# A ring of ten expert rows in place of twelve, and seven query weight blocks kept on the chip in place of three

### What is the reference?

```python
x = x + concat(rwkv_out, attn_out) @ w_out
x = x + PEER(rms_norm(x, norm_ffn_g))

def peer_block(t, w_q, key1, key2, down, up):
    q = (t @ w_q).reshape(T, PEER_HEADS, 2, PEER_HALF)
    s1 = einsum('thd,nd->thn', q[:, :, 0], key1)
    s2 = einsum('thd,nd->thn', q[:, :, 1], key2)
    v1, i1 = lax.top_k(s1, 16)
    v2, i2 = lax.top_k(s2, 16)
    ...
    best_s, pos = lax.top_k(cand_s, 16)
    expert = take_along_axis(cand_i, pos, axis=-1)
    gate = softmax(best_s, axis=-1)
    u = take(down, expert, axis=0)
    act = gelu(einsum('thed,td->the', u, t))
    vv = take(up, expert, axis=0)
    return einsum('the,thed->td', gate * act, vv)
```

### Which lines change?

The ring of expert rows has ten places (each 128 x 2048 floats) in place of twelve. Seven blocks of w_q stay on the chip in place of three (each 128 x 1024 floats). So the memory taken is the same. In each prompt tile 17 blocks are streamed in place of 21, and the once-only load has seven blocks in place of three. The tables of slots and all else are as before.

```diff
-RING = 12
+RING = 10
 DIAGS = 8
 VECTOR_CREDIT = 8
 WRING = 6
 W_BLOCKS = 24
-W_KEPT = (15, 19, 23)
+W_KEPT = (8, 11, 13, 15, 18, 20, 23)
```

### Where does the old version spend its time?

How to read it: one execution, slowest core, us unless ns; L and a number is a source line. 1 busy time by engine, 2 the same in 40 slices (tenths; PEclk the granted TensorE clock), 3 DMA queues, 4 the chain that set the end, 5 groups by cost and what they waited for, 6 DMA issues and landing times.

```text
span 3733.8 us, 42873 instructions
## 1 busy us (share of the span) xinstructions
PE 2952.8 (79%) x13812; PEld 1721.0 (46%) x13812; DVE 2821.9 (76%) x5855; ACT 1261.2 (34%) x3891; POOL 1550.2 (42%) x1323
## 2 busy tenths in 40 slices
PE   7999988777877787788778877878887778786646
PEld 4655646353544454445435453635363536452212
DVE  2121348879878987998798889888988898788775
ACT  2212123324332443344234323442434243323223
POOL 1333124433443444444344434443544344435554
PEclk9999998898989888988898889979987989898669
DMA  8323549999999999999999999999999999999998
GB/s 267 108 97 135 176 172 425 420 424 382 405 425 425 412 412 425 426 404 414 425 426 405 417 425 426 399 426 424 425 396 426 425 426 402 425 412 427 427 427 353
DMA packets 239126, 1409.33 MB, mean 377 GB/s; under 512 B 27427, under 2 KB 52771, under 8 KB 91430
## 3 DMA queue, kind: packets, MB, share of 16 engines
q0 software_dynamic: 170784, 1223.91, 78.6%
q1 hardware_dynamic: 57046, 164.97, 11.5%
q10 hardware_dynamic: 11072, 17.70, 1.4%
HBM read 1373.56 MB, written 34.17 MB: 377 GB/s over the span
## 4 chain that ended last, share of the span: by engine, by line
DVE 31%; PE 27%; DMA 16%; issue 6%; ACT 4%; POOL 2%; DVEq 0%; POOLq 0%; PEldq 0%
DVE ex_rows L1684 12%; DMA ex_rows<-experts,mx_expert 12%; PE mx_ps L1670 10%; DMA mx_xs<-w_q 4%; DVE mx_acc L1694 3%; PE mx_ps L1313 3%; PE mx_ps L1338 2%; PE mx_ps L1072 2%; POOL ex_rows L1629 2%; PE mx_ps L1084 2%; PE mx_ps L1037 1%; PE mx_ps L1075 1%; DVE mx_pqb L1435 1%; DVE mx_fac L1436 1%; DVE mx_pqb L1433 1%
## 5 line engine op out<-in xcount | busy, mean ns | idle before, releaser
L1629 POOL DMA_INDIRECT ex_rows<-experts,mx_expert x1152 | 1417.9, 1231 | 1801.5 <-PE mx_ps L1670 966.0
L1670 PE MATMUL mx_ps<-ex_rows,ex_diag 128*128 128x512 f32 x2636 | 1389.4, 673 | 394.9 <-ACT ex_diag L1650 388.9
L1684 DVE CUSTOM_DVE_ANT_0 ex_rows<-ex_rows,mx_acc 128x1024 f32<-128x1024 f32 x1152 | 1376.8, 1222 | 288.9 <-DMA ex_rows<-experts,mx_expert 267.9
L1670 PEld LDWEIGHTS mx_ps<-ex_rows,ex_diag 128*128 128x128 f32 x2636 | 532.5, 214 | 1125.0 <-issue 1117.8
L1640 ACT ACTIVATE ex_coef<-ex_coef 128x1 f32<-128x1 f32 x1152 | 220.3, 201 | 1640.3 <-DVE ex_coef L1684 1638.3
L1694 DVE SCALAR_TENSOR_TENSOR mx_acc<-ex_rows,ex_coef,mx_acc 128x1024 f32<-128x1024 f32 x493 | 632.3, 1283 | 45.0 <-ACT ex_coef L1643 31.4
L1493 PE MATMUL mx_ps<-pj_w,pj_hT 128*128 128x432 f32 x768 | 292.7, 540 | 5.5 <-ACT mx_acc L1506 4.7
L1643 ACT ACTIVATE ex_coef<-ex_coef,mx_gate 128x1 f32<-128x1 f32 x1152 | 283.3, 284 | 9.9
L1650 ACT ACTIVATE ex_diag<-cn_ident,ex_coef 128x128 f32<-128x128 f32 x659 | 245.1, 393 | 9.7
L1493 PEld LDWEIGHTS mx_ps<-pj_w,pj_hT 128*128 128x128 f32 x768 | 147.1, 195 | 137.6 <-issue 134.9
L1533 POOL TENSOR_TENSOR st_split<-mx_acc 128x432 f32<-128x432 f32 (+1 forms) x40 | 41.4, 1034 | 261.5 <-ACT mx_acc L1506 223.3
(11 more groups left out here) (324 smaller groups left out, 3591.3 us busy)
## 6 DMA issues: line engine op xcount, KB each, us to landing
mx_fac<-w_q SPq DMA_DIRECT2D x46, 512.0 KB, 13.8
mx_ex<-w_out SPq DMA_DIRECT2D x36, 512.0 KB, 9.5
mx_ex<-w_q SPq DMA_DIRECT2D x36, 512.0 KB, 20.1
ex_rows<-experts,mx_expert POOLq DMA_INDIRECT x1152, 15.8
proj_rows<-mx_acc ACTq DMA_DIRECT2D x48, 216.0 KB, 1.9
mx_p_cur<-w_q SPq DMA_DIRECT2D x19, 512.0 KB, 14.6
mx_xs<-w_q SPq DMA_DIRECT2D x19, 512.0 KB, 17.2
mx_fac<-w_out SPq DMA_DIRECT2D x18, 512.0 KB, 17.1
```

Source lines behind the costliest of these rows:

```text
L1629: pool.indirect_dma_start(rows[:, g % RING, :], None, A["experts"], bass.IndirectOffsetOnAxis(expert[:, t % 2, s:s + 1], 0))\
L1670: last = pe.matmul(bank(6 + c), diag[:, diags.due(t, n) % DIAGS, :], up[:, r, c * 512:(c + 1) * 512], start=n == 0, stop=n == len(on_pe(t) ...
L1684: dve.tensor_tensor_reduce(out=down[:, r, :], in0=down[:, r, :], in1=tn[:, :], scale=1.0, scalar=0.0, op0=ALU.mult, op1=ALU.add, accum_out ...
```

### How fast was the old version?

| what | value |
|---|---|
| time, median of three runs | 3732.89 us |
| time of the profiled execution | 3735.61 us |
| span in its profile | 3733.8 us |
| busy: TensorE matmul, VectorE, ScalarE, GpSimd | 2952.8, 2821.9, 1261.2, 1550.2 us |
| moved by DMA | 1409.33 MB, mean 377 GB/s |
| of that the gathers' queue | 1223.91 MB, 78.6% of 16 engines' span |
| of that the direct loads and stores of SyncE's queue | 164.97 MB, 11.5% |
| DMA busy share from 760 to 3440 us, by windows of 335 us | 0.99 to 1.01, at 407 to 420 GB/s |
| DMA busy share from 425 to 760 us | 0.76, at 314 GB/s |
| chain that ended last: VectorE, TensorE, DMA | 31%, 27%, 16% of the span |
| gathers: VectorE's wait for a row, in total | 267.9 us, 189 times |
| query products: TensorE's weight load and matmul waiting for a weight block | 70.6 us and 60.3 us, 52 and 48 times |

### What happened to the run time?

The kernel now needs 0.75% more time.

The changed kernel takes 3763.1 us (median of four runs, 3762.25 to 3769.25) against 3734.07 us for the kernel before, measured with it. The ratio is 1.0075, with a 95% interval of 1.0063 to 1.0086: slower by 28 us. The profiled execution took 3762.25 us, its span is 3760.5 us.

What follows compares the result with a forecast made beforehand. DMA traffic was taken to bound the kernel from about 760 us on. From 3733 us, minus 34 for saved weight loads, plus 18 for the shorter ring, it forecast 3717 us, 8 times in 10 between 3688 and 3758 us.

Steps and rivals of the forecast that it cites:

- the extra loads: Start of the loop, first tile: four more loads of kept blocks, counted as free because that tile is not yet DMA-bound.
- The saved weight loads: Each prompt tile: four fewer 512 KB weight blocks, 4.9 us a tile, 34 us over seven tiles.
- The cost of the ring: Expert-row prefetch: two rows less cost only where the DMA runs dry, 2.5 us a tile, 18 us in seven tiles.
- one swing of two rows: Ring of expert rows: two rows are 4.9 us of queued work, the most a dry spot can grow per tile.
- two short dips of a tile: Windows 1650 to 1670 and 1690 to 1710 us, DMA busy 0.94 and 0.97: existing dry spots that could grow.
- The way to the other side: Both dips of a tile grow by the whole 4.9 us: 69 us against 34, 3768 us; slower had chance 0.33.

### Why was the prediction wrong?

The cause, stated outright: the two ring places cost more than the four weight blocks save. With the ring of ten alone the kernel was 47 us slower (ratio 1.0127, 1.0103 to 1.0151); with seven blocks taken from the chip and the ring left at twelve it was 31 us faster (0.9916, 0.99 to 0.9933). Together the change is 28 us slower (1.0075, 1.0063 to 1.0086), where 16 us faster was forecast. 47 less 31 leaves 16 us slower; the extra loads at the start have some 5 us by the traces, and the rest is within the intervals, which are 9 and 6 us wide to either side for the two parts.

A pass of the loop (one tile, 358 us before) is told here in four stages: a first and a second mixing stage, the query stage, in which the query products read the w_q blocks, and the routing stage with its top-8 searches. The expert rows are gathered and used in all four.

- **The saved weight loads: right.** The prediction had 34 us for 28 blocks that need not be fetched. Alone, this part gave 31 us. It came as a shorter query stage (37.9 us in place of 42.0 per tile), as the query products no longer wait for their weights.
- **The cost of the ring: the step that failed, 18 us against 47.** The prediction said that two rows less only shorten the queue while the DMA is saturated, and put 2.5 us a tile, half of one swing of two rows, on two short dips of a tile, where the DMA was busy for 0.94 and 0.97. The ring of ten alone cost 6.7 us per tile. In its trace the dips did deepen, to 0.88 and 0.94, but the first mixing stage around them lost only 1.4 us. 4.7 us were lost in the second mixing stage, where the DMA runs at 421 to 423 GB/s and a share of 1.01 with either ring. That stage has no dry spot to grow. It is long because of what is left to fetch when it begins: 53.7 MB with the ring of ten alone and 53.9 MB with both parts, 52.0 MB before.
- **Where those bytes had been moved before.** In the routing stage the DMA was busy to 1.01 at 426 GB/s, and the prediction took that for a stage bound by it. It was not: with the changed kernel the rate there is 412 GB/s and the stage takes 92.30 us as before, since VectorE is busy for 89 of them. The DMA was filling the ring ahead. In the first mixing stage too the rate fell, from 404 to 381 GB/s, for 1.4 us of time in that tile. With two places less the DMA stops sooner in these stages, and the second mixing stage has to make it up. So the prediction was right that the cost arises where the ring keeps the DMA from working; it looked for it at two dips, and not in stretches that showed a full or nearly full DMA before.
- **The way to the other side was named, with another place.** The prediction's counter-case was that each swing of the ring from full to empty costs the whole two rows, 4.9 us, at both dips. The size is near what the second mixing stage lost (4.7 us, with 1.4 us in the first mixing stage and 1.1 in the routing), but the place was not the dips. That its 3768 us comes so near to the 3763 measured is luck: it had 69 us for the ring, and 47 were measured. A ring of eleven cost 27 us, so the price goes about by places.
- **The extra loads: a small step that, by the traces, failed too.** They were taken as free, since the first tile was held not to be bound by the DMA (a share of 0.76 from 425 to 760 us). That mean covers a start of 107 us at 0.23; from 531.8 us, where the first pass begins, to 760 us the DMA was at 422 GB/s and 1.01. The stretch in which the loads fall took 54.2 us with them and 48.5 without, in one trace each. The total time does not show it: both parts without the extra loads took 3762.27 us, the changed kernel 3763.1.

The Trainium skill, Perfetto Trace Analysis, section Optimization Strategy, says that a kernel can have several regimes in which the most-contended engine changes. The trace agrees: within one tile of 360 us VectorE sets the routing stage (89 of 92 us busy) and the DMA the second mixing stage, though the DMA's share before the change is 1.01 in both. The same page's section Roofline puts a single core's ceiling at its 16 DMA engines, about 435 GB/s in all. The stages here in which the DMA is busy throughout reach 421 to 426.

What stays open: whether the saved loads are worth less with the short ring. Both parts without the extra loads measured 1.0067 (1.005 to 1.0084) where the product of the parts is 1.0042, and the intervals do not tell these apart. The traces speak against it: a steady tile gains 3.4 us from the saved loads with a ring of twelve (358.0 to 354.6) and 3.7 us with ten (364.7 to 361.0). Open too is how much of the ring's price is places and not bytes. With the rows halved two places still cost 16.8 us, and there the trace shows places held by rows not yet added, for which the gathers wait some 9 us at a time; how much of the 47 us with whole rows is due to that was not separated.

### What carries over to other kernels?

A DMA that is busy all the time does not bound every stage: in a stage that an engine limits it is fetching ahead, and what it gains there is as much as the buffers hold. Before trading buffer places for fewer bytes, cut the loop into stages, find those in which an engine is busy nearly throughout and those that wait for data, and price a place at one transfer's time for each pass (here 1.05 MB, 2.5 us at 422 GB/s), as if it were bytes in the waiting stage. That rule is drawn from this one kernel. Here one place held 8 KB per partition and was worth over 20 us, and two weight blocks of the same size 15.

### What did the runs show that was not expected?

A stage's rate and DMA share told nothing of whether the DMA limits it: in the kernel before, the routing stage (the one with the top-8 searches) had the highest rate of the tile, 426 GB/s, and after the change it had lost 14 GB/s without getting longer. The second mixing stage had 422 to 423 GB/s in both kernels and got 4.2 us longer in the tile shown. And with the rows cut to half the bytes and the DMA busy for 0.79 of the second mixing stage, two ring places were still worth 16.8 us (3511.64 against 3494.82).
